# A decoder layer on one core: the block products of the feed-forward stage in another order, and three kinds of VectorE work (multiplications, two kinds of low halves) moved to GpSimd

## The chip, the cores and the metric

The kernel runs on one core of a Trainium2 chip. A core has five engines that work side by side, each through its own queue of instructions, in order: TensorE (PE in the profile, with its weight loads as PEld), VectorE (DVE), ScalarE (ACT), GpSimd (POOL) and SyncE (SP), which starts the transfers. They wait for each other by semaphores. The metric is the time of one execution on the device in microseconds; the median of three runs before the change is 1983.88 us (1983.19 to 1984.32).

## The reference

One inference step of a hybrid decoder layer for 1024 prompt tokens and 64 sample tokens. The part that the change touches is the feed-forward stage:

```python
x = x + mix @ lp["w_out"]
h = rms_norm(x, lp["norm_ffn"])
x = x + (jax.nn.silu(h @ lp["w_gate"]) * (h @ lp["w_up"])) @ lp["w_down"]
x = x + jax.nn.sigmoid(rms_norm(x, lp["norm_ple"]) @ lp["w_ple_gate"]) * (pe @ lp["w_ple_proj"])
```

All is fp32. The model width is 1024, the inner width D_FF is 2816. Ahead of it stand the combined input projection, a depthwise convolution, latent attention over the prompt and over paged caches, and the output projection.

## The kernel before

The stages follow each other: projections and convolution, attention over the prompt, attention over the cache pages, output projection with normalisation (to about 915 us), the feed-forward stage (about 915 to 1840 us), and a last stage with the per-layer embedding. The change lies in the feed-forward stage alone.

**How it is tiled.** The tokens are taken in two halves (`c` = 0 and 1 in the code): four prompt tiles with the 64 sample tokens, 576 columns, and then the other four prompt tiles, 512 columns. In each half the inner width is walked in 11 groups of 256 (`g`). A group has a gate unit (`u` = 0) and an up unit (`u` = 1). A unit multiplies a 256 by 1024 block of weights with the tokens; both are cut in two by two blocks, and seven products of blocks (numbers 0 to 6) with sums before and after do the work of eight. A product has 288 columns in the first half and 256 in the second.

**Precision.** Every operand is split into a high half, rounded to the fast format by ScalarE (names ending in `_hi`), and a low half, what is left of it, a subtraction (`_lo`). Each block is then three matmuls: high by high, low by high, high by low (lines 2254 to 2256). A product is 4 blocks deep, so 12 matmuls, and a unit 84.

**One group, engine by engine.** PE runs the gate unit, then the down products of the group before (`downs`), nine in the first half and eight in the second, then the up unit. The down products use two banks of PSUM (6 and 7) in turn: the third has to wait until DVE has added the first to the residual `x2`.

ScalarE makes the high halves of the weights of the next unit (`high_w`), of the down weights (`high_wd`) and of the activations (`high_a`), copies product 0 out of PSUM (`p_one`) and applies silu to the gate's four outputs.

DVE makes the low halves of the next unit's weights (`low_w`, line 1972, seven a unit), adds the products out of PSUM (`add`, line 2086, seven a unit), and in the up unit multiplies gate and up outputs (`mult`, line 2098, four) and makes the low halves of the activations (`low_a`, line 2105, four). The low halves of the down weights (`low_wd`, line 2074) stand two in the gate unit and two in the up unit. After the gate unit come the down additions (`down_add`, line 2160). Seven sums out of the products are numbered by their place in `sum_ready`; the gate's sums are written to `gate_s`, where the activations of the previous group stand until their low halves are made, so the first gate sum waits for `aT_ready` (line 2119).

POOL makes the four sums of weight blocks that three of the products need (`weight_sums`, lines 971 to 980): `w_diff` and a sum in place first, then `w_back`, then `w_rest`. The first waits until the previous unit's `w_diff` has been split (`w_split`), the last until the unit before is split wholly.

**What sets the order.** It is written out by hand in the code of each engine; the groups 1 to 9 are a hardware loop with the same body. SP loads the next weights when the low halves of those in the buffer are made.

## Time and profile before

| what | value |
|---|---|
| median of the runs | 1983.88 us |
| the profiled execution | 1979.52 us, its span 1977.7 us |
| PE busy | 1766.8 us, 89% of the span |
| DVE busy | 1398.0 us, 71% |
| ACT busy | 748.4 us, 38% |
| POOL busy | 646.2 us, 33% |
| mean granted clock of PE | 0.960 of full speed |

The busy shares are of the whole span. Consecutive operations on an engine overlap a little: an operation that is shown with 0.68 us may be followed by the next after 0.60. In the rows below a time of start is in microseconds from the start of the span, the number behind it how long the operation took (or the merged ones, with their count), and the brackets how long the engine sat idle before it and what ended the wait.

### The profile page before, as it was taken

How to read it: one execution, taken by the hardware profiler on the slowest of the kernel's cores; microseconds unless marked ns; L12 is line 12 of the kernel's file. 1: busy time of each engine (PE TensorE's matmuls, PEld its weight loads, DVE VectorE, ACT ScalarE, POOL GpSimd, SP SyncE). 2: the span in 40 equal slices, each digit the busy share in tenths (PEclk: the TensorE clock that was granted, in tenths of full speed). 3: DMA queues.
4: the chain of work that ended last, by engine and by line, in shares of the span. 5: the costliest groups of instructions: out<-in, count | busy, mean ns of one | idle time of the engine just before them, and what ended most of it. 6: DMA issues, size and time to landing. Idle time of an engine off the chain costs nothing.

```text
span 1977.7 us, 31498 instructions
## 1 busy us (share of the span) xinstructions
PE 1766.8 (89%) x10796; PEld 1533.6 (78%) x10796; DVE 1398.0 (71%) x2307; ACT 748.4 (38%) x1555; POOL 646.2 (33%) x437
## 2 busy tenths in 40 slices
PE   7999898999999998898899988998788998898998
PEld 7999776768888887677788877787687887787786
DVE  5467876766888887467767776667877677676643
ACT  5212455645443445334333332234333334334111
POOL 2205774205554555015323232222433233220000
PEclk9999999999999999998899998999899999999999
DMA  6210000012312221201221211321123213213011
GB/s 216 77 33 16 7 1 1 1 48 83 107 51 57 66 66 49 75 1 43 88 83 64 84 65 64 103 67 65 64 69 104 83 64 102 89 64 133 30 40 39
DMA packets 112122, 126.56 MB, mean 64 GB/s; under 512 B 25923, under 2 KB 98144, under 8 KB 112013
## 3 DMA queue, kind: packets, MB, share of 16 engines
q1 hardware_dynamic: 110019, 124.23, 19.6%
q8 instruction: 58, 0.95, 0.2%
q10 hardware_dynamic: 2002, 1.03, 0.2%
q14 instruction: 43, 0.35, 0.1%
HBM read 119.33 MB, written 6.26 MB: 64 GB/s over the span
## 4 chain that ended last, share of the span: by engine, by line
PE 54%; DVE 24%; issue 8%; ACT 5%; POOL 4%; SPq 3%; DMA 1%; DVEq 1%; ACTq 0%; POOLq 0%
PE ps L2254 14%; PE ps L2256 14%; PE ps L2255 14%; DVE w_lo L1972 5%; DVE arena L2086 3%; DVE gate_s L2098 2%; POOL stats L814 2%; ACT w_hi L1353 2%; PE ps L2663 2%; DVE t_lo L1967 1%; PE ps L2496 1%; DVE arena L1606 1%; PE ps L570 1%; SPq L672 1%; DVE arena L2160 1%
## 5 line engine op out<-in xcount | busy, mean ns | idle before, releaser
L2254 PE MATMUL ps<-t_hi,w_hi 128*128 128x288 f32 (+1 forms) x1232 | 361.9, 294 | 23.9 <-DVE gate_s L2086 17.0
L2256 PE MATMUL ps<-t_hi,w_lo 128*128 128x288 f32 (+1 forms) x1232 | 359.1, 292 | 0.0
L2255 PE MATMUL ps<-t_lo,w_hi 128*128 128x288 f32 (+1 forms) x1232 | 359.0, 291 | 0.0
L2254 PEld LDWEIGHTS ps<-t_hi,w_hi 128*128 128x128 f32 x1232 | 236.4, 192 | 30.5 <-issue 16.2
L2254 PE MATMUL ps<-wd_hi,a_hi 128*128 128x512 f32 x352 | 159.1, 452 | 92.2 <-DVE arena L2160 79.3
L2255 PEld LDWEIGHTS ps<-t_lo,w_hi 128*128 128x128 f32 x1232 | 236.4, 192 | 1.0
L2256 PEld LDWEIGHTS ps<-t_hi,w_lo 128*128 128x128 f32 x1232 | 236.1, 192 | 0.0
L2160 DVE TENSOR_TENSOR arena<-arena,ps 128x512 f32<-128x512 f32 x187 | 126.3, 686 | 149.2 <-PE ps L2256 136.7
L985 POOL TENSOR_TENSOR arena<-arena,mhalf 128x32 f32<-128x32 f32 x32 | 177.1, 5535 | 144.3 <-DVE arena L1985 144.3
L971 POOL TENSOR_TENSOR arena<-w_raw 128x512 f32<-128x512 f32 x44 | 69.3, 1576 | 459.8 <-DVE w_lo L1972 454.8
L2254 PEld LDWEIGHTS ps<-wd_hi,a_hi 128*128 128x128 f32 x352 | 75.4, 214 | 128.5 <-DVE arena L2160 90.0
L1972 DVE TENSOR_TENSOR w_lo<-w_raw,w_hi 128x512 fp32r<-128x512 f32 x176 | 139.7, 794 | 47.7 <-ACT w_hi L1353 47.3
L2254 PE MATMUL ps<-cw_hi,pT_hi 128*128 128x288 f32 x512 | 161.1, 315 | 10.1 <-DVE pT_lo L1887 9.4
L1606 DVE SCALAR_TENSOR_TENSOR arena<-arena,tapw 128x1024 f32<-128x1024 f32 x120 | 161.7, 1348 | 1.5
L2255 PE MATMUL ps<-wd_lo,a_hi 128*128 128x512 f32 x352 | 153.2, 435 | 0.0
L2256 PE MATMUL ps<-wd_hi,a_lo 128*128 128x512 f32 x352 | 152.5, 433 | 0.0
L2255 PE MATMUL ps<-cw_lo,pT_hi 128*128 128x288 f32 x512 | 150.9, 295 | 0.0
L2256 PE MATMUL ps<-cw_hi,pT_lo 128*128 128x288 f32 x512 | 150.9, 295 | 0.0
L1972 DVE TENSOR_TENSOR w_lo<-arena,w_hi 128x512 fp32r<-128x512 f32 x132 | 112.9, 855 | 27.4 <-ACT w_hi L1353 24.6
L1281 ACT ACTIVATE arena<-ps 128x512 f32<-128x512 f32 x128 | 76.6, 598 | 134.8 <-PE ps L2256 134.6
L1479 ACT ACTIVATE arena<-ps 128x288 f32<-128x288 f32 (+1 forms) x44 | 17.3, 394 | 289.7 <-PE ps L2256 288.9
L1353 ACT ACTIVATE w_hi<-w_raw 128x512 fp32r<-128x512 f32 x176 | 109.7, 624 | 26.1 <-PE ps L2256 23.9
(341 smaller groups left out, 4360.3 us busy)
## 6 DMA issues: line engine op xcount, KB each, us to landing
w_raw<-in_w_gate SPq DMA_DIRECT2D x22, 1024.0 KB, 5.4
w_raw<-in_w_up SPq DMA_DIRECT2D x22, 1024.0 KB, 5.9
arena<-in_cache_ckv SPq DMA_DIRECT2D x128, 128.0 KB, 2.0
w_uk<-in_w_down SPq DMA_DIRECT2D x22, 512.0 KB, 3.5
w_uv<-in_w_down SPq DMA_DIRECT2D x22, 512.0 KB, 4.4
arena<-in_x_prompt SPq DMA_DIRECT2D x16, 512.0 KB, 5.4
gw_raw<-in_w_in SPq DMA_DIRECT2D x8, 512.0 KB, 6.2
w_out<-in_w_out SPq DMA_DIRECT2D x1, 4096.0 KB, 13.3
```

The costliest lines, as they stand in the source:

```text
L814: return nc.gpsimd.tensor_tensor(out, ms, mhalf[0:ms.shape[0], 0:count], ALU.pow)
L971: nc.gpsimd.tensor_tensor(w_diff, w_part(u, 0), w_part(u, 4), ALU.subtract).then_inc(s_("w_pool"), 1)
L985: nc.gpsimd.tensor_tensor(rstd_k[:, 4 * q:4 * q + 4, :], ms_k[:, 4 * q:4 * q + 4, :], mhalf[:, 0:4 * NH].rearrange("p (g h) -> p g h", h=N ...
L1281: nc.scalar.activation(ksq[n % 2].rearrange("p (a n) -> p a n", a=2), ps[:, bank:bank + 2, kc], ACT.Square)
L1353: nc.scalar.activation(w_hi_r[q].rearrange("p (k c) -> p k c", c=P), w_part(u, q), ACT.Copy).then_inc(s_("w_hi_ready"), 1)
L1606: ins = nc.vector.scalar_tensor_tensor(y_of(c), glu[:, c, k:k + SEQ], tapw[:, c, k:k + 1], y_of(c), ALU.mult, ALU.add)
L1972: nc.vector.tensor_tensor(w_lo_r[q].rearrange("p (k c) -> p k c", c=P), w_part(u, q), w_hi[q].rearrange("p (k c) -> p k c", c=P), ALU.subt ...
L2086: nc.vector.tensor_tensor(out[:, 0:n], part[:, 0:n], ps[:, PRODUCT_BANK[u][product], 0:n], ALU.add).then_inc(s_("sum_ready"), 1)
L2160: nc.vector.tensor_tensor(d, d, ps[:, 6 + e % 2, :], ALU.add).then_inc(s_("dn_evac"), 1)
L2254: mm(out, left[0], right[0], start=start, stop=False)
L2255: mm(out, left[0], right[1], start=False, stop=False)
L2256: return mm(out, left[1], right[0], start=False, stop=stop)
```

## The change

Products. A unit's order on PE was 0, 3, 6, 1, 4, 2, 5 and is now 0, 3, 6, 2, 1, 4, 5; the banks of PSUM are given out anew, and the tables that say at which count a product or its split operand is done follow. ScalarE's high halves and DVE's low halves go in the new order.

DVE. `low_wd`, `mult` and `low_a` are gone from it. What is left of a unit are seven sums and seven low halves of weights, each sum standing after the low half that it leaves room for. The copies of the sample tokens' activations (`a_s`, first half) go to ScalarE.

POOL. It gets the three, beside `weight_sums`, which can now be called in parts: the first two sums, the third, the fourth. In a gate unit it does two low halves of down weights and the four weight sums of the gate unit of the next group; in an up unit two low halves, a multiplication, a low half, two multiplications, the first two weight sums, a multiplication, the third sum, three low halves, the fourth sum.

```diff
-DONE_AT = {0: 1, 3: 2, 6: 3, 1: 4, 4: 5, 2: 6, 5: 7}
-TOKEN_AT = {0: 1, 3: 2, 1: 3, 6: 4, 4: 5, 2: 6, 5: 7}
-PRODUCT_BANK = ({0: 0, 3: 1, 6: 2, 1: 3, 4: 4, 2: 5, 5: 1}, {0: 0, 3: 5, 6: 2, 1: 3, 4: 4, 2: 1, 5: 5})
+DONE_AT = {0: 1, 3: 2, 6: 3, 2: 4, 1: 5, 4: 6, 5: 7}
+TOKEN_AT = {0: 1, 3: 2, 1: 3, 6: 4, 2: 5, 4: 6, 5: 7}
+PRODUCT_BANK = ({0: 0, 3: 1, 6: 2, 2: 3, 1: 4, 4: 5, 5: 1}, {0: 0, 3: 3, 6: 2, 2: 1, 1: 4, 4: 5, 5: 3})
 OUT_AT = (((0, 0), 1), ((1, 0), 4), ((1, 1), 5), ((0, 1), 7))
 FFN_TILES = 5
...
-            def weight_sums(c, g, u):
+            def weight_sums(c, g, u, places):
 
                 done = unit_at(c, g, u)
                 pool.wait_ge(s_(f"gu_loaded{u}"), 16 * (g + GROUPS * c + 1))
                 first = isinstance(done, int) and done == 0
-                if first:
+                if 1 in places and first:
                     pool.wait_ge(s_("m_xT"), NT)
+                if 1 in places and not first:
+                    pool.wait_ge(s_("w_split"), PRODUCTS * (done - 1) + DONE_AT[1])
+                if 1 in places:
+                    nc.gpsimd.tensor_tensor(w_diff, w_part(u, 0), w_part(u, 4), ALU.subtract).then_inc(s_("w_pool"), 1)
+                    nc.gpsimd.tensor_tensor(w_part(u, 4), w_part(u, 4), w_part(u, 6), ALU.add).then_inc(s_("w_pool"), 1)
+                if 3 in places:
+                    pool.wait_ge(s_("w_pool"), w_sum(c, g, u, 2))
+                    nc.gpsimd.tensor_tensor(w_back, w_part(u, 4), w_part(u, 0), ALU.subtract).then_inc(s_("w_pool"), 1)
+                if 4 in places:
+                    pool.wait_ge(s_("w_pool"), w_sum(c, g, u, 3))
+                    if not first:
+                        pool.wait_ge(s_("w_split"), PRODUCTS * done)
+                    nc.gpsimd.tensor_tensor(w_rest, w_part(u, 3), w_back, ALU.subtract).then_inc(s_("w_pool"), 1)
+
+            def low_wd(c, g, pieces):
+                for j in pieces:
+                    pool.wait_ge(s_("wd_hi_ready"), 4 * (g + GROUPS * c) + j + 1)
+                    w = slice(j % 2 * HALF, (j % 2 + 1) * HALF)
+                    nc.gpsimd.tensor_tensor(wd_lo_r[:, j // 2, w], wd_raw[j // 2][:, w], wd_hi[:, j // 2, w], ALU.subtract).then_inc(s_("wd_split"), 1)
+
+            def mult(c, g, j):
+
+                n, (f, h), place = HALVES[c][1], *OUT_AT[j]
+                part = (c_sum, c_sum, p_three, p_two)[j]
+                pool.wait_ge(s_("sum_ready"), 7 * unit_at(c, g, 1) + place)
+                if j == 0:
+                    pool.wait_ge(s_("silu_ready"), 4 * (g + GROUPS * c) + 4)
+                out = gate_s[:, f, h * n:(h + 1) * n]
+                nc.gpsimd.tensor_tensor(out, out, part[:, 0:n], ALU.mult).then_inc(s_("glu_ready"), 1)
+
+            def low_a(c, g, j):
+                n, (f, h), _ = HALVES[c][1], *OUT_AT[j]
+                pool.wait_ge(s_("act_high"), 2 * NT + 4 * (g + GROUPS * c) + j + 1)
+                w = slice(h * n, (h + 1) * n)
+                nc.gpsimd.tensor_tensor(a_lo_r[f][:, w], gate_s[:, f, w], a_hi[f][:, w], ALU.subtract).then_inc(s_("aT_ready"), 1)
+
+            def gate_pool(wd, following):
+                if wd:
+                    low_wd(*wd, (2, 3))
+                if following:
+                    weight_sums(*following, (1, 3, 4))
+
+            def up_pool(c, g, pieces, following):
+
+                low_wd(c, g, pieces)
+                mult(c, g, 0)
+                low_a(c, g, 0)
+                mult(c, g, 1)
+                mult(c, g, 2)
+                if following:
+                    weight_sums(*following, (1,))
                 else:
-                    pool.wait_ge(s_("w_split"), PRODUCTS * (done - 1) + DONE_AT[1])
-                nc.gpsimd.tensor_tensor(w_diff, w_part(u, 0), w_part(u, 4), ALU.subtract).then_inc(s_("w_pool"), 1)
-                nc.gpsimd.tensor_tensor(w_part(u, 4), w_part(u, 4), w_part(u, 6), ALU.add).then_inc(s_("w_pool"), 1)
-                pool.wait_ge(s_("w_pool"), w_sum(c, g, u, 2))
-                if not first:
-                    pool.wait_ge(s_("w_split"), PRODUCTS * (done - 1) + DONE_AT[2])
-                nc.gpsimd.tensor_tensor(w_back, w_part(u, 4), w_part(u, 0), ALU.subtract).then_inc(s_("w_pool"), 1)
-                pool.wait_ge(s_("w_pool"), w_sum(c, g, u, 3))
-                if not first:
-                    pool.wait_ge(s_("w_split"), PRODUCTS * done)
-                nc.gpsimd.tensor_tensor(w_rest, w_part(u, 3), w_back, ALU.subtract).then_inc(s_("w_pool"), 1)
+                    low_a(c, g, 1)
+                mult(c, g, 3)
+                if following:
+                    weight_sums(*following, (3,))
+                    low_a(c, g, 1)
+                low_a(c, g, 2)
+                low_a(c, g, 3)
+                if following:
+                    weight_sums(*following, (4,))
...
-            with pool.Fori(1, GROUPS) as g:
-                weight_sums(0, g, 0)
-                weight_sums(0, g, 1)
-            weight_sums(1, 0, 0)
+            gate_pool(None, (0, 1, 0))
+            up_pool(0, 0, (0, 1), (0, 1, 1))
+            with pool.Fori(1, GROUPS - 1) as g:
+                gate_pool((0, g - 1), (0, g + 1, 0))
+                up_pool(0, g, (0, 1), (0, g + 1, 1))
+            gate_pool((0, GROUPS - 2), (1, 0, 0))
+            up_pool(0, GROUPS - 1, (0, 1, 2, 3), None)
...
+            weight_sums(1, 0, 1, (1, 3, 4))
+            gate_pool(None, (1, 1, 0))
+            up_pool(1, 0, (0, 1), (1, 1, 1))
+            with pool.Fori(1, GROUPS - 1) as g:
+                gate_pool((1, g - 1), (1, g + 1, 0))
...
+                        if j == 3 and c == 0:
+                            for s in range(2):
+                                nc.scalar.activation(a_s[s], gate_s[:, s, 2 * n - NS:2 * n], ACT.Copy)
                         nc.scalar.activation(a_hi_r[f][:, h * n:(h + 1) * n], gate_s[:, f, h * n:(h + 1) * n], ACT.Copy).then_inc(s_("act_high"), 1)
...
@@ -1489,14 +1550,15 @@
                 high(6)
                 if turn is not None:
                     scale_turn(turn)
+                high(2)
+                high_a(0)
                 high(1)
-                high_a(0)
+                silu(1)
                 high(4)
-                high(2)
-                for j in (1, 2):
-                    silu(j)
-                    high_a(j)
+                high_a(1)
+                silu(2)
                 high(5)
+                high_a(2)
                 silu(3)
                 high_a(3)
...
                 low(0)
-                if wd and len(wd[2]) != 2:
-                    low_wd(*wd)
-                elif wd:
-                    low_wd(*wd[0:2], wd[2][0:1])
                 if not (isinstance(k, int) and k == 0):
                     dve.wait_ge(s_("sum_ready"), 7 * k)
                     dve.wait_ge(s_("glu_ready"), NU + 4 * G)
                 if u == 0 and not first:
                     dve.wait_ge(s_("aT_ready"), 4 * G)
-                if u == 1:
-                    dve.wait_ge(s_("silu_ready"), 4 * G + 4)
                 dve.wait_ge(s_("part_copied"), k + 1)
                 add(out_of(0, c_sum), p_one, 3, 1, 0)
                 low(3)
-                mult(0, c_sum)
-                if wd and len(wd[2]) == 2:
-                    low_wd(*wd[0:2], wd[2][1:2])
                 if 0 in gains:
                     gain_h(*gains[0])
                 low(6)
-                low(1)
-                low_a(0)
-                low(4)
-                if 1 in gains:
-                    gain_h(*gains[1])
                 add(p_two, p_one, 2, 2, 0)
+                low(2)
                 add(p_three, p_two, 1, 3, 2)
                 if u:
                     dve.wait_ge(s_("glu_ready"), NU + 4 * G + 1)
                 add(out_of(1, c_sum), p_three, 6, 4, 3)
-                low(2)
+                low(1)
                 add(out_of(2, p_three), p_three, 4, 5, 4)
-                mult(1, c_sum)
                 add(p_two, p_two, 4, 6, 3)
-                mult(2, p_three)
+                if 1 in gains:
+                    gain_h(*gains[1])
+                low(4)
                 add(out_of(3, p_two), p_two, 5, 7, 6)
                 low(5)
-                mult(3, p_two)
-                if u == 1 and c == 0:
-                    dve.wait_ge(s_("glu_ready"), NU + 4 * G + 4)
-                    for f in range(2):
-                        ch.link(nc.vector.tensor_copy(a_s[f], gate_s[:, f, 2 * n - NS:2 * n]))
-                for j in (1, 2, 3):
-                    low_a(j)
...
@@ -2739,13 +2762,12 @@
                     pe.wait_ge(s_("x2_ready"), NT)
                 freed(4)
                 product(6)
+                freed(7)
+                product(2)
                 product(1)
-                freed(6)
-                product(4)
                 if len(turns) > 1:
                     turn_h(*turns[1])
-                freed(7)
-                product(2)
+                product(4)
                 pe.wait_ge(s_("sum_ready"), 7 * m + 1)
```

In the following rows of the program `wd_lo` are the low halves of the down weights, `w_raw1` the up weights, `gate_s` the gate outputs and then the activations, `a_lo` the low halves of the activations, `arena` mostly sums. First POOL, in the loop of the first half before the change: the sums of the gate unit and of the up unit.

```order
L971 TENSOR_TENSOR arena<-w_raw0 128x512
L972 TENSOR_TENSOR w_raw0<-w_raw0 128x4x128
...
L976 TENSOR_TENSOR arena<-w_raw0 128x512
...
L980 TENSOR_TENSOR arena<-w_raw0,arena 128x512
...
L971 TENSOR_TENSOR arena<-w_raw1 128x512
L972 TENSOR_TENSOR w_raw1<-w_raw1 128x4x128
...
L976 TENSOR_TENSOR arena<-w_raw1 128x512
...
L980 TENSOR_TENSOR arena<-w_raw1,arena 128x512
```

And POOL after the change in an up unit of the second half (group 0):

```order
L987 TENSOR_TENSOR wd_lo<-w_uk,wd_hi 128x512 x2
L997 TENSOR_TENSOR gate_s<-gate_s,arena 128x256
L1003 TENSOR_TENSOR a_lo<-gate_s,a_hi0 128x256
L997 TENSOR_TENSOR gate_s<-gate_s,arena 128x256 x2
L972 TENSOR_TENSOR arena<-w_raw1 128x512
L973 TENSOR_TENSOR w_raw1<-w_raw1 128x4x128
L997 TENSOR_TENSOR gate_s<-gate_s,arena 128x256
L976 TENSOR_TENSOR arena<-w_raw1 128x512
L1003 TENSOR_TENSOR a_lo<-gate_s,a_hi1 128x256 x2
L1003 TENSOR_TENSOR a_lo<-gate_s,a_hi0 128x256
L981 TENSOR_TENSOR arena<-w_raw1,arena 128x512
```

The multiplications and the low halves of the activations now stand among the weight sums of the next up unit, three of the low halves behind the third sum.

DVE before the change, in the gate unit of the last group, from the first low half after the first gate sum to the last one before the down additions:

```order
L1972 TENSOR_TENSOR w_lo3<-w_raw1,w_hi3 128x512
L2074 TENSOR_TENSOR wd_lo<-w_uv,wd_hi 128x512
L1972 TENSOR_TENSOR w_lo6<-w_raw1,w_hi6 128x512
L1972 TENSOR_TENSOR w_lo1<-arena,w_hi1 128x512
L1972 TENSOR_TENSOR w_lo4<-w_raw1,w_hi4 128x512
L2086 TENSOR_TENSOR arena<-arena,ps 128x256 x2
L2086 TENSOR_TENSOR gate_s<-arena,ps 128x256
L1972 TENSOR_TENSOR w_lo2<-arena,w_hi2 128x512
L2086 TENSOR_TENSOR gate_s<-arena,ps 128x256
L2086 TENSOR_TENSOR arena<-arena,ps 128x256
L2086 TENSOR_TENSOR gate_s<-arena,ps 128x256
L1972 TENSOR_TENSOR w_lo5<-arena,w_hi5 128x512
```

The same stretch of DVE after the change:

```order
L2034 TENSOR_TENSOR w_lo3<-w_raw1,w_hi3 128x512
L2034 TENSOR_TENSOR w_lo6<-w_raw1,w_hi6 128x512
L2143 TENSOR_TENSOR arena<-arena,ps 128x256
L2034 TENSOR_TENSOR w_lo2<-arena,w_hi2 128x512
L2143 TENSOR_TENSOR arena<-arena,ps 128x256
L2143 TENSOR_TENSOR gate_s<-arena,ps 128x256
L2034 TENSOR_TENSOR w_lo1<-arena,w_hi1 128x512
L2143 TENSOR_TENSOR gate_s<-arena,ps 128x256
L2143 TENSOR_TENSOR arena<-arena,ps 128x256
L2034 TENSOR_TENSOR w_lo4<-w_raw1,w_hi4 128x512
L2143 TENSOR_TENSOR gate_s<-arena,ps 128x256
L2034 TENSOR_TENSOR w_lo5<-arena,w_hi5 128x512
```

The low half of the down weights is gone, and sums and low halves alternate.

## Rows read from the trace of the kernel before

**Rows 1.** The page's costliest groups: busy us, mean ns, idle before, its end.

```profile
L2254 PE MATMUL ps<-wd_hi,a_hi 128*128 128x512 f32 x352 | 159.1, 452 | 92.2 <-DVE arena L2160 79.3
...
L2160 DVE TENSOR_TENSOR arena<-arena,ps 128x512 f32<-128x512 f32 x187 | 126.3, 686 | 149.2 <-PE ps L2256 136.7
```

**Rows 2.** Waits of PE, 970:1360 and 1420:1830: total us, times, longest.

```profile
PE ps L2254 <- DVE arena L2160: 35.1, 9, 3.9
...
PE ps L2254 <- DVE arena L2160: 40.0, 10, 4.0
PE ps L2254 <- DVE gate_s L2086: 10.1, 10, 2.2
```

**Rows 3.** PE in order of time, first half: start, us, operation, [idle before].

```profile
1042.71 0.30 PE L2254 MATMUL ps<-t_hi,w_hi 128*128 128x288 f32 x1
...
1052.67 0.40 PE L2254 MATMUL ps<-t_hi,w_hi 128*128 128x288 f32 x1 [0.23 <-DVE gate_s L2086]
...
1054.37 0.40 PE L2254 MATMUL ps<-wd_hi,a_hi 128*128 128x512 f32 x1
...
1061.23 0.80 PE L2254 MATMUL ps<-wd_hi,a_hi 128*128 128x512 f32 x1 [3.90 <-DVE arena L2160]
```

**Rows 4.** Timeline of DVE in the same group.

```profile
1052.10 0.45 DVE L2086 TENSOR_TENSOR gate_s<-arena,ps 128x288 f32<-128x288 f32 x1
...
1060.49 1.28 DVE L2160 TENSOR_TENSOR arena<-arena,ps 128x512 f32<-128x512 f32 x2
```

**Rows 5.** Stretches after that wait: PE, PEld, DVE, ACT, POOL busy, PEclk.

```profile
1061.00:1067.00 6.00, 5.77 (x14) 4.10 (x16) 1.71 (x4) 0.00 (x0) 0.92 (x1) 0.50 0.00 0
1067.00:1074.00 7.00, 7.00 (x30) 4.53 (x27) 3.20 (x5) 0.00 (x0) 0.00 (x0) 0.99 0.56 189
```

**Rows 6.** Timeline of PE in one group of the second half.

```profile
1531.53 0.79 PE L2254 MATMUL ps<-wd_hi,a_hi 128*128 128x512 f32 x1 [4.03 <-DVE arena L2160]
```

**Rows 7.** Timeline of DVE in the same group.

```profile
1522.49 0.41 DVE L2086 TENSOR_TENSOR gate_s<-arena,ps 128x256 f32<-128x256 f32 x1
...
1530.79 1.28 DVE L2160 TENSOR_TENSOR arena<-arena,ps 128x512 f32<-128x512 f32 x2
```

**Rows 8.** Groups of POOL by shape: count, busy us, mean ns, idle before.

```profile
L907 POOL TENSOR_TENSOR kT_lo<-arena,k_hi 96x1024 fp32r<-96x1024 f32 x6 | 14.2, 2366 | 59.1 <-ACT k_hi L1201 59.1
...
L922 POOL TENSOR_TENSOR cw_lo<-arena,cw_hi 128x128 fp32r<-128x128 f32 x8 | 3.6, 450 | 0.0
```

**Rows 9.** Timeline of POOL, weight sums in the first half.

```profile
997.83 1.44 POOL L971 TENSOR_TENSOR arena<-w_raw 128x512 f32<-128x512 f32 x1 [20.15 <-DVE w_lo L1972]
999.23 1.75 POOL L972 TENSOR_TENSOR w_raw<-w_raw 128x512 f32<-128x512 f32 x1
...
1014.89 1.27 POOL L972 TENSOR_TENSOR w_raw<-w_raw 128x512 f32<-128x512 f32 x1
```

**Rows 10.** Timeline of DVE, two stretches, subtractions beside those of POOL.

```profile
998.65 1.17 DVE L1972 TENSOR_TENSOR w_lo<-w_raw,w_hi 128x512 fp32r<-128x512 f32 x1 [0.53 <-ACT w_hi L1353]
...
1011.88 0.68 DVE L1972 TENSOR_TENSOR w_lo<-w_raw,w_hi 128x512 fp32r<-128x512 f32 x1
1012.48 0.68 DVE L1972 TENSOR_TENSOR w_lo<-arena,w_hi 128x512 fp32r<-128x512 f32 x1
...
1014.79 0.45 DVE L2086 TENSOR_TENSOR gate_s<-arena,ps 128x288 f32<-128x288 f32 x1
1015.16 1.55 DVE L1972 TENSOR_TENSOR w_lo<-arena,w_hi 128x512 fp32r<-128x512 f32 x1
...
1489.15 1.63 DVE L1972 TENSOR_TENSOR w_lo<-arena,w_hi 128x512 fp32r<-128x512 f32 x1
```

**Rows 11.** Groups of ScalarE (ACT): the high halves of the activations.

```profile
L1471 ACT ACTIVATE a_hi<-gate_s 128x288 fp32r<-128x288 f32 (+1 forms) x88 | 37.7, 429 | 117.4 <-DVE gate_s L2098 117.4
```

More of the change, by code:

```diff
@@ L1422, in _ @@
             high_w(0, 0, 0, 6)
-            high_w(0, 0, 0, 1)
-            for q in (4, 2, 5):
+            for q in (2, 4, 5):
                 high_tokens(0, q)
+                if q == 4:
+                    high_w(0, 0, 0, 1)
                 high_w(0, 0, 0, q)
@@ L1532, in _ @@
             unit_act(0, GROUPS - 1, 1, (1, 0, 0), wd=(0, GROUPS - 1, (0, 1, 2, 3)), turn=3)
-            for q in (0, 3, 1, 6, 4, 2, 5):
+            for q in (0, 3, 1, 6, 2, 4, 5):
                 high_tokens(1, q)
@@ L2060, in _ @@
             low_w(0, 0, 0, 6)
-            low_w(0, 0, 0, 1)
-            for q in (4, 2, 5):
+            for q in (2, 4, 5):
                 low_tokens(0, q)
+                if q == 4:
+                    low_w(0, 0, 0, 1)
                 low_w(0, 0, 0, q)
@@ L2162, in ffn_dve @@
             def ffn_dve(c, g, first=False):
-                unit_dve(c, g, 0, (c, g, 1), wd=None if first else (c, g - 1, (2, 3)))
+                unit_dve(c, g, 0, (c, g, 1))
                 if not first:
@@ L2202, in _ @@
             unit_dve(1, 0, 0, (1, 0, 1))
[L2203 removed]
+            unit_dve(1, 0, 1, (1, 1, 0))
             with ch.loop(GROUPS - 2, 0) as i:
@@ L2206, in _ @@
             nt_dve_mean(dve, "c", NT + 1, P, 0)
-            unit_dve(1, last, 0, (1, last, 1), wd=(1, last - 1, (2, 3)))
+            unit_dve(1, last, 0, (1, last, 1))
             nt_dve_scale(dve, "c", NT + 1, x2[:, END_TILES[0], :], P, 0, xn4)
@@ L2210, in _ @@
                 down_add(1, last - 1, e)
-            unit_dve(1, last, 1, None, wd=(1, last, (0, 1, 2, 3)))
+            unit_dve(1, last, 1, None)
             for e in range(DOWNS[1]):
```

44 lines of the change are left out of this document (13 added, 31 removed).

## The prediction

> **What bounds the kernel now.** I read the costliest groups first, then the waits of TensorE (PE), then one group of the feed-forward stage on each engine in order of time. In the list of groups the only large idle time of PE ahead of matmuls is 92.2 us in front of the down products, 79.3 of it ended by the VectorE (DVE) addition of line 2160, which empties the two banks of those products [rows 1]. The waits by stretch split it: nine waits of some 3.9 us in the first half of the tokens, ten of 4.0 in the second, so one in each of 19 groups [rows 2].
>
> One group of the first half shows why. PE begins the gate unit at 1042.71, its last product at 1052.67 after a wait of 0.23, the down products at 1054.37; it does two of them and then stands 3.90 us until 1061.23 [rows 3]. DVE adds its first gate sum only at 1052.10, that is 9.39 after the unit's start, and reaches the first down addition at 1060.49, another 8.39 later, working all the time [rows 4]. So the group's length is set by DVE: when the gate's sums may begin, and how long DVE is from there to the down additions. After the wait PE stands at the lower of its two clock levels, 0.50 of 2.4 GHz, and does 14 matmuls in 6 us where it does 30 in the next 7 [rows 5]; 14 at that rate take 3.3, so the wait costs 3.9 and at least some 1.7 to 2.5 more. In the second half the two DVE marks lie at 1522.49 and 1530.79, 8.30 apart, and PE waits until 1531.53 for 4.03 [rows 6, 7].
>
> **What the change does to DVE and GpSimd (POOL).** Per group it takes from DVE four low halves of down weights, four multiplications and four low halves of activations, and gives them to POOL. POOL then has 20 operations in a group instead of 8. A POOL operation of 128 columns takes 0.45, one of 1024 takes 2.37 [rows 8], so 2.14 ns a column: 1.27 for 512, as the row at 1014.89 has it [rows 9], 0.79 for 288 and 0.72 for 256. No row has a multiplication of 288 columns there; I take the same price for it, with 0.45 and 1.27 as its bounds.
>
> What decides is a second thing that rows show. DVE's subtractions read two operands from SBUF, and so does every POOL operation here. One such DVE operation alone takes 0.68 and starts the next 0.60 later (1011.88 and 1012.48) [rows 10]. Issued while POOL is at work it took 1.17 (998.65), 1.55 (1015.16) and 1.63 (1489.15), ending 0.55 after POOL's operation ended; POOL's next operation in turn took 1.75 instead of 1.27 (999.23), and one issued during a DVE subtraction 1.44 (997.83) [rows 9, 10]. The two engines take turns, whole operations at a time. A DVE addition with one operand in PSUM is not touched: 0.45 at 1014.79, in the middle of a POOL operation. The Trainium skill (SBUF — State Buffer, section Who interferes with whom) states it as a rule: a VectorE operation with two SBUF inputs and a GpSimd operation that reads SBUF exclude each other, and the second "fully blocks until the first finishes". The rows bear it out. By that rule alone a subtraction that arrives at random would wait half of 1.27, 0.64, where I take 0.75 from the rows below; the sum would be 10 us less, 2006 instead of 2016.
>
> **The chain after the change, first half.** Count from the gate unit's first matmul.
>
> The gate's first sum overwrites the activations, so line 2119 makes DVE wait until all four low halves of the previous group are done. Before, DVE had done them itself. Now they stand on POOL, behind the multiplications and behind the first three weight sums of the next up unit. A unit's product takes (1052.67 - 0.23 - 1042.71) / 6 = 1.62 and a unit 11.3 [rows 3]. In the new order product 1 is the fifth, so it ends 11.3 - 8.1 = 3.2 before the gate unit begins; DVE adds it and then product 6, 0.45 each and 0.1 for the dependence, and POOL can multiply output 1 from about -1.9. From there POOL has in its order two multiplications, two weight sums, a multiplication, a weight sum, three low halves: 6 x 0.79 + 3 x 1.27 = 8.55. Four DVE subtractions fall in that stretch (1, 4, 5 of the up unit, 0 of the gate unit) and take their turn at 0.5 each (1.75 - 1.27): 2.0. With 0.3 for hand-overs the last low half ends at -1.9 + 10.9 = 9.0. ScalarE's high half before it, and the two small copies that go to ScalarE (each at most the 0.43 of a 288-column one [rows 11]), lie beside the third weight sum of 1.27. So the gate's first sum stands at 9.0 instead of 9.39: 0.4 won, though DVE does 0.60 x 4 + 0.37 x 8 = 5.4 us less in a group (0.37 is 0.45 less the same overlap of 0.08).
>
> From the first sum to the first down addition DVE has seven additions and six subtractions: 7 x 0.37 + 0.45 for three dependences + 6 x 0.60 = 6.65, against 8.39 before. POOL is busy all through it: the fourth weight sum, two low halves of down weights, then three or four sums of the next group, at least 6 x 1.27 = 7.6 and more with the turns. Subtraction 1 is safe, since POOL's next sum waits for it; I let the other five meet a POOL operation, at 0.49 to 0.95 more than the 0.68 alone (1.17 and 1.63), and take the mean of the three rows (1.17, 1.55, 1.63), some 0.75: 3.75. That makes 10.4, so the first down addition comes at 19.4 instead of 17.78. **The group grows by 1.6 us.** Bounds: no turns at all, -1.9 + 8.55 + 0.3 + 6.65 = 13.6, 4.2 less than before; every one of the nine POOL operations lengthened by 0.48 and all six subtractions by 0.95, 11.3 + 12.3 = 23.6, 5.8 more.
>
> Second half, the same way with 256 columns: POOL 6 x 0.72 + 3 x 1.27 + 2.0 + 0.3 = 10.4 from about -1.65, so 8.8; before, the mark lies between 8.3 (9.39 by 256/288) and 9.4, in the middle 8.8 too. DVE then has 7 x 0.33 + 0.45 + 3.6 + 3.75 = 10.1 instead of 8.30. The group grows by 1.8.
>
> Other edits. The down products now wait for POOL's low halves of the weights: 9.0, the fourth sum and two low halves with turns, 5 us, so about 14 instead of 11.66. That wait of 2.5 is covered, since the down additions let PE go on at 20.1 (19.4 and the 0.74 from 1060.49 to 1061.23) and PE needs 2.8 for the two products ahead of it; without that cover it would cost 2.5. The loads of the next down weights wait for the same low halves on SP; they are needed a whole unit later and stay hidden. The new order of products lets DVE spread its additions; the products themselves cost the same, and the wait of 0.2 to 1.0 ahead of product 5 [rows 2, 3] lies ahead of the down wait, so it moves nothing. The clock falls after the wait as it does now; I leave that at no change. The first and last groups of each half I count at nothing, within 5 us either way.
>
> Sum: 9 x 1.6 + 10 x 1.8 = 32.4. The profiled execution took 1979.52 (its span 1977.7), the median of the runs 4.4 more. 1979.5 + 32.4 + 4.4 = **2016 us**, slower by 1.6%.
>
> A price on which the skill differs: the GPSIMD Engine Reference (Elementwise — side-by-side cycle accounting) has 2.6 cycles an element for a two-input tensor_tensor at 1.2 GHz. By estimate 288 columns then take 0.62 instead of 0.79, and the group would grow by 0.6 only, 1996. For 512 columns the page makes 1.11 and the row says 1.27, so I keep the row.
>
> **Rivals.**
> - *Turns are rare, and the change works as meant (faster).* If subtractions mostly slip between POOL's operations, DVE is relieved of 5.4 us and the wait shrinks. For it: the subtractions at 1011.88 and 1012.48 run undisturbed now. Against: they do because POOL then idles, with 8 operations a group; afterwards it has 20. With half the turns the down addition comes at 1.3 to 1.4 earlier than now, 19 x 1.35 = 26 less, and a shorter wait keeps part of the clock, up to 1.7 x 19 = 32 more: about 1940. It decides from where the turns cost less than 4.1 us of the 5.75 that I count. 20%.
> - *POOL's ring is longer still.* All turns at their upper bound, 5.8 us a group, would be 2094; half of that excess, or a second stretch at the low clock after the new wait for the down weights (1.7 x 19 = 32), gives 2048 to 2056. For it: POOL's twelve new operations stand in one queue in the order of the code, so one that waits holds all. Against: most of their inputs are early. 11%.
> - *Nothing moves.* What DVE sheds and what the turns cost cancel within 4 us, the 0.2% that runs of this kernel can tell from no change. 6%.
>
> The forecast itself, 1990 to 2046, has 63%. Slower by over 0.2%: 63 + 11 = 74%; faster 20%; same 6%. For 8 in 10 I leave out most of the upper rival and the far part of the faster one: 1966 to 2050.
>
> **What would show it.** In the changed kernel's profile the subtractions of weights on DVE should mean 1.1 to 1.3 us, against the 0.68 of one alone, POOL's weight sums 1.6 to 1.8, and POOL should be some 25 us busy in each group. DVE's first gate sum should wait for POOL's last low half, near 9 us into the gate unit; PE should wait twice before and within the down products, for POOL's low halves of the weights and again for the down additions. If those subtractions stay near 0.7, or the second wait is gone, I am wrong.

## The result and the profile after

The changed kernel takes 1973.52 us (median of 5 runs, 1967.09 to 1978.22) against 1983.88 beside it: ratio 0.9941, interval [0.9917, 0.9965]. It is faster by 0.6%, where 1.6% slower was forecast. The profiled execution took 1968.25, its span 1966.4, so 11.3 us less span than before.

From the page of the changed kernel, the costliest groups that answer to [rows 1], and the subtractions on DVE:

```profile
L2034 DVE TENSOR_TENSOR w_lo<-w_raw,w_hi 128x512 fp32r<-128x512 f32 x176 | 215.8, 1236 | 112.2 <-ACT w_hi L1410 108.6
...
L2277 PE MATMUL ps<-wd_hi,a_hi 128*128 128x512 f32 x352 | 158.4, 450 | 84.2 <-POOL wd_lo L987 40.3
...
L2034 DVE TENSOR_TENSOR w_lo<-arena,w_hi 128x512 fp32r<-128x512 f32 x132 | 141.0, 1068 | 2.9 <-ACT w_hi L1410 2.2
```

The subtractions mean 1.24 and 1.07 us, together 1.16, where 1.1 to 1.3 was forecast; POOL's weight sums mean 1.53, a little under the 1.6 to 1.8 forecast. The idle time of PE ahead of the down products went only from 92.2 to 84.2, but half of it now ends with POOL. The waits of PE in the two halves (total us, times, longest), as in [rows 2]:

```profile
PE ps L2277 <- POOL wd_lo L987: 17.1, 9, 2.2
PE ps L2277 <- DVE arena L2183: 15.7, 9, 1.8
```

```profile
PE ps L2277 <- POOL wd_lo L987: 23.2, 10, 2.5
PE ps L2277 <- DVE arena L2183: 15.7, 12, 3.0
```

One wait of 3.9 to 4.0 became two, mostly of 1.8 to 2.5 ahead of the down products and of 1.4 to 1.8 (once 3.0) behind the second of them. One group of the first half in order of time, PE, to be laid beside [rows 3]:

```profile
1165.48 0.30 PE L2277 MATMUL ps<-t_hi,w_hi 128*128 128x288 f32 x1
...
1178.62 0.49 PE L2277 MATMUL ps<-wd_hi,a_hi 128*128 128x512 f32 x1 [1.83 <-POOL wd_lo L987]
...
1179.65 0.40 PE L2278 MATMUL ps<-wd_lo,a_hi 128*128 128x512 f32 x1
...
1180.58 0.63 PE L2278 MATMUL ps<-wd_lo,a_hi 128*128 128x512 f32 x1
...
1184.70 0.50 PE L2277 MATMUL ps<-wd_hi,a_hi 128*128 128x512 f32 x1 [1.78 <-DVE arena L2183]
1185.03 0.40 PE L2278 MATMUL ps<-wd_lo,a_hi 128*128 128x512 f32 x1
```

The gate unit begins at 1165.48. The column after the start is the duration: 0.40 is a 512-column matmul at the high clock level, 0.63 one at the low level (they then follow each other 0.43 instead of 0.235 apart). Before, the low level lay behind the wait, where every matmul counts. Now it lies in the two products between the waits, and PE goes on at 1184.70 at the high level. Granted clock of the two stretches (last columns: PEclk, DMA share, GB/s), against the 0.50 of [rows 5]:

```profile
1180.00:1183.00 3.00, 2.92 (x8) 1.73 (x6) 3.00 (x6) 2.05 (x5) 2.47 (x2) 0.51 0.00 0
1183.00:1187.00 4.00, 2.30 (x10) 1.90 (x11) 2.84 (x4) 0.21 (x1) 3.40 (x3) 0.94 0.00 0
```

DVE in the same group, to be laid beside [rows 4]:

```profile
1173.94 0.46 DVE L2143 TENSOR_TENSOR gate_s<-arena,ps 128x288 f32<-128x288 f32 x1 [1.62 <-POOL a_lo L1003]
...
1182.66 1.39 DVE L2034 TENSOR_TENSOR w_lo<-arena,w_hi 128x512 fp32r<-128x512 f32 x1
1183.97 1.27 DVE L2183 TENSOR_TENSOR arena<-arena,ps 128x512 f32<-128x512 f32 x2
```

And POOL:

```profile
1163.62 1.96 POOL L997 TENSOR_TENSOR gate_s<-gate_s,arena 128x288 f32<-128x288 f32 x2 [0.38 <-DVE arena L2143]
...
1169.70 1.29 POOL L976 TENSOR_TENSOR arena<-w_raw 128x512 f32<-128x512 f32 x1
1170.96 2.80 POOL L1003 TENSOR_TENSOR a_lo<-gate_s,a_hi 128x288 fp32r<-128x288 f32 x3
...
1174.96 3.42 POOL L987 TENSOR_TENSOR wd_lo<-w_uv,wd_hi 128x512 fp32r<-128x512 f32 x2
```

DVE's first gate sum waits for POOL's last low half (8.5 us into the unit, forecast 9.0), the first down addition starts at 18.5 (forecast 19.4, before 17.8), and the two low halves of the down weights take 1.71 each with the turns. So the waits that were forecast are there, and DVE is later than before. The group is shorter all the same. The table counts from the gate unit's first matmul; medians over the eight or nine groups of the loop, in us. The lines of the order alone and of the changed kernel without its first wait belong to experiments below.

| | first gate sum | first down addition | PE goes on | from there to the next gate unit | group |
|---|---|---|---|---|---|
| first half: before | 9.39 | 17.79 | 18.52 | 23.3 | 41.8 |
| order alone | 8.88 | 17.12 | 17.85 | 23.2 | 41.0 |
| changed | 8.46 | 18.52 | 19.25 | 21.7 | 40.95 |
| changed, first wait taken away | 8.46 | 18.54 | 19.27 | 24.0 | 43.2 |
| second half: before | 9.03 | 17.32 | 18.06 | 20.0 | 38.0 |
| order alone | 8.52 | 16.62 | 17.35 | 20.0 | 37.3 |
| changed | 8.80 | 18.78 | 19.50 | 18.5 | 37.95 |
| changed, first wait taken away | 8.79 | 18.78 | 19.51 | 20.7 | 40.2 |

PE goes on 0.7 and 1.4 us later than before, and what follows is 1.5 us shorter. Over the loops the first half gained 9.4 us (327.7 instead of 337.0 for eight groups, counted here from down products to down products; three of these took 42.4 to 42.9 before, with a longer low stretch), the second half 0.3 in nine; the rest, 1.6, is in the groups outside the loops.

One group of the second half shows what the place of the low clock is worth. PE in an ordinary group and in the one that took 39.4 us instead of 37.95:

```profile
1631.13 0.79 PE L2277 MATMUL ps<-wd_hi,a_hi 128*128 128x512 f32 x1 [2.44 <-POOL wd_lo L987]
1631.72 0.63 PE L2278 MATMUL ps<-wd_lo,a_hi 128*128 128x512 f32 x1
...
1637.15 0.50 PE L2277 MATMUL ps<-wd_hi,a_hi 128*128 128x512 f32 x1 [1.65 <-DVE arena L2183]
1637.49 0.40 PE L2278 MATMUL ps<-wd_lo,a_hi 128*128 128x512 f32 x1
```

```profile
1669.07 0.49 PE L2277 MATMUL ps<-wd_hi,a_hi 128*128 128x512 f32 x1 [2.44 <-POOL wd_lo L987]
1669.40 0.39 PE L2278 MATMUL ps<-wd_lo,a_hi 128*128 128x512 f32 x1
...
1675.07 0.80 PE L2277 MATMUL ps<-wd_hi,a_hi 128*128 128x512 f32 x1 [2.96 <-DVE arena L2183]
1675.66 0.63 PE L2278 MATMUL ps<-wd_lo,a_hi 128*128 128x512 f32 x1
```

Same first wait, same moment at which PE goes on (19.5 into the unit). Where the clock falls between the waits, nothing is lost; where it stays up and falls behind the second, seven matmuls at the low level cost 1.5 us. In 17 of the 18 groups of the loops it fell between the waits.

### The profile page after: what moved, and what is told of

Same layout as the page of the kernel before. It is cut to its first block, busy times and chain, and to the rows that moved or that the text cites. A ratio compares the mean times of both kernels' runs of the same rounds, so it can differ in the third digit from the quotient of the medians.

```text
span 1966.4 us, 31466 instructions
## 1 busy us (share of the span) xinstructions
PE 1766.3 (90%) x10796; PEld 1530.1 (78%) x10796; DVE 1343.4 (68%) x2021; ACT 751.9 (38%) x1577; POOL 955.3 (49%) x701
## 4 chain that ended last, share of the span: by engine, by line
PE 37%; POOL 23%; issue 21%; DVE 11%; ACT 4%; SPq 3%; DMA 1%; POOLq 0%; DVEq 0%; ACTq 0%
PE ps L2277 9%; PE ps L2279 8%; PE ps L2278 8%; POOL wd_lo L987 4%; POOL w_raw L973 3%; POOL gate_s L997 3%; POOL arena L976 2%; POOL arena L972 2%; POOL arena L981 2%; POOL stats L814 2%; PE ps L2686 2%; POOL a_lo L1003 2%; PE ps L2519 1%; DVE arena L1668 1%; PE ps L570 1%
## 5 line engine op out<-in xcount | busy, mean ns | idle before, releaser
L2034 DVE TENSOR_TENSOR w_lo<-w_raw,w_hi 128x512 fp32r<-128x512 f32 x176 | 215.8, 1236 | 112.2 <-ACT w_hi L1410 108.6
L2277 PE MATMUL ps<-wd_hi,a_hi 128*128 128x512 f32 x352 | 158.4, 450 | 84.2 <-POOL wd_lo L987 40.3
L987 POOL TENSOR_TENSOR wd_lo<-w_uk,wd_hi 128x512 fp32r<-128x512 f32 x44 | 66.5, 1527 | 225.4 <-ACT wd_hi L1501 225.4
L2034 DVE TENSOR_TENSOR w_lo<-arena,w_hi 128x512 fp32r<-128x512 f32 x132 | 141.0, 1068 | 2.9 <-ACT w_hi L1410 2.2
```

What stands on the lines that cost most here:

```text
L987: nc.gpsimd.tensor_tensor(wd_lo_r[:, j // 2, w], wd_raw[j // 2][:, w], wd_hi[:, j // 2, w], ALU.subtract).then_inc(s_("wd_split"), 1)
L2034: nc.vector.tensor_tensor(w_lo_r[q].rearrange("p (k c) -> p k c", c=P), w_part(u, q), w_hi[q].rearrange("p (k c) -> p k c", c=P), ALU.subt ...
L2277: mm(out, left[0], right[0], start=start, stop=False)
```

## The experiments

Theory A: the change moved the low clock under cover, that is into work whose end PE would wait for anyway, by a first wait that PE did not have before. Theory B: the gain is that of the new order of products and of a lighter DVE. Each result below is the median time, the ratio to the kernel before, run beside it, and the 95% interval of the ratio.

**A wait added to the kernel before.**

```diff
             def downs(c, g, end=False, hold=None):
+                if hold is not None:
+                    pe.wait_ge(s_("sum_ready"), 7 * hold + 2)
```

> The kernel before, with one wait more on PE: in the loops' groups the down products start only when DVE has made the second sum of the gate unit (about 13.3 us into the unit instead of 11.7), which is where they start in the changed kernel. Nothing else is moved. Theory A (the low clock is hidden): the two products ahead of the wait for the down additions now run at the low clock, inside a time that PE would wait anyway, and what follows runs at full clock; the group gets about 1.5 us shorter, the kernel some 18 x 1.5 = 27 us faster, about 1957 us. Theory B (the gain of the change comes from the new order of products and the lighter DVE): the added wait is covered by the one behind it, so no change, 1980 to 1988 us; or the low clock only starts earlier and lasts as long, then slower by up to 1 us a group.

1966.16 us, ratio 0.9919 [0.99, 0.9939]: an added wait, with nothing taken away, makes the kernel faster by 16 us, not by the 27 expected. Two neighbouring groups tell why only half:

```profile
1221.05 0.49 PE L2254 MATMUL ps<-wd_hi,a_hi 128*128 128x512 f32 x1 [1.73 <-DVE arena L2086]
...
1226.01 0.61 PE L2254 MATMUL ps<-wd_hi,a_hi 128*128 128x512 f32 x1 [1.91 <-DVE arena L2160]
1226.42 0.63 PE L2255 MATMUL ps<-wd_lo,a_hi 128*128 128x512 f32 x1
```

```profile
1262.88 0.49 PE L2254 MATMUL ps<-wd_hi,a_hi 128*128 128x512 f32 x1 [1.76 <-DVE arena L2086]
...
1264.42 0.63 PE L2256 MATMUL ps<-wd_hi,a_lo 128*128 128x512 f32 x1
...
1267.81 0.50 PE L2254 MATMUL ps<-wd_hi,a_hi 128*128 128x512 f32 x1 [0.33 <-DVE arena L2160]
1268.15 0.39 PE L2255 MATMUL ps<-wd_lo,a_hi 128*128 128x512 f32 x1
```

With a wait of 1.7 to 1.9 the low stretch lies between the waits in 4 of the 18 groups, behind both in 11, and 3 have none in the down products; the mean group of the loops got shorter by 1.1 and 0.65 us.

**The first wait taken out of the changed kernel.**

```diff
-                pe.wait_ge(s_("wd_split"), 4 * (g + GROUPS * c + 1))
+                pe.wait_ge(s_("wd_hi_ready"), 4 * (g + GROUPS * c + 1))
+                pe.wait_ge(s_("wd_split"), 4 * (g + GROUPS * c) + 2)
...
-                                            (wd_hi_r[:, s, w], wd_lo_r[:, s, w])
+                                            (wd_hi_r[:, s, w], wd_lo_r[:, 0, w])
```

> The changed kernel without its first wait: PE's down products use the first two low halves of the down weights in place of the last two, so they need not wait for POOL's last two (these are still made, with the same instructions; the output is off by that). Theory A: the products start 1.9 to 2.4 us earlier at full clock, the wait for the down additions grows to about 5 us and the low clock lies behind it, in the open; each group gets some 1.5 us longer, the kernel about 28 us slower than the changed one, 2000 us. Theory B (the wait costs what it is long): the kernel gets faster by up to 1.9 to 2.4 us a group, 40 us, or stays where it is (the end is set by DVE).

2003.64 us, ratio 1.0121 [1.0095, 1.0147], 30 us slower than the changed kernel by the medians, 36 by the ratios (1.0121 against 0.9941); 28 were expected. PE starts the down products at once and at the high level, stands 5.16 and then runs at the low level in the open:

```profile
1185.20 0.39 PE L2277 MATMUL ps<-wd_hi,a_hi 128*128 128x512 f32 x1
...
1193.32 0.79 PE L2277 MATMUL ps<-wd_hi,a_hi 128*128 128x512 f32 x1 [5.16 <-DVE arena L2183]
1193.91 0.63 PE L2278 MATMUL ps<-wd_lo,a_hi 128*128 128x512 f32 x1
```

DVE's marks are those of the changed kernel (table). Behind the longer wait the low stretch is longer too, 10 matmuls in the mean of the 18 groups (6 to 14), against 8.4 (6 to 13) behind the wait of 3.9 in the kernel before. These two runs rule out that a wait costs its length, and carry theory A.

**DVE's and POOL's order in the changed kernel, one step each.** In the first, one low half behind the second down addition; in the second, the third weight sum behind the low halves of the activations.

```diff
-                add(out_of(3, p_two), p_two, 5, 7, 6)
-                low(5)
+                add(out_of(3, p_two), p_two, 5, 7, 6)
+                if tail:
+                    low(5)
...
                         down_add(c, g - 1, e)
+                        if e == 1:
+                            low_w(c, g, 1, 5)
```

> The changed kernel with one low half of the up weights (product 5's, the last ahead of the down additions on DVE) moved behind the second down addition, in the loops' groups. If DVE's stretch from the first gate sum to the first down addition sets the end of the second wait, that wait falls from 1.4 to 1.8 us to nearly nothing and the group gets shorter by 1.2 to 1.4 us less what of the low clock comes into the open: 10 to 24 us faster than the changed kernel, 1950 to 1963 us. If PE's pace is set elsewhere (low halves for the up unit, POOL), no change.

1944.47 us, 0.9812 [0.9791, 0.9834]. The first down addition comes at 17.22 and 17.42, 1.3 earlier, and the groups take 39.65 and 36.6. That is 26 us faster than the changed kernel by the ratios, a little more than the 10 to 24 expected: hardly any of the low clock came into the open.

```diff
                 if following:
-                    weight_sums(*following, (3,))
                     low_a(c, g, 1)
...
-                    weight_sums(*following, (4,))
+                    weight_sums(*following, (3, 4))
```

> The changed kernel with POOL's third weight sum of the up unit behind the three low halves of the activations instead of ahead of them. If DVE's first gate sum is set by POOL's queue, it comes 1.3 us earlier (7.2 us into the gate unit instead of 8.5), and the first down addition by 0.7 to 1.3; the wait for POOL's low halves of the down weights stays or shifts by less than 0.5. 10 to 22 us faster than the changed kernel, 1951 to 1964 us. If the activations' multiplications or high halves set that time, no change.

1956.2 us, 0.9873 [0.9856, 0.9889], as expected. The first gate sum comes at 7.06 and 7.37 (1.4 earlier), the down addition 1.0 earlier, and the wait for the low halves of the down weights ends 0.5 later. So the chain of POOL's queue, first gate sum, DVE's stretch and down addition is what bounds the group, as the prediction had it, in the first half: the group takes 39.9, 1.0 less. In six of the nine groups of the second half it takes 37.55, only 0.4 less, and another end decides. The first wait has grown to 3.8 to 4.1 us in all nine:

```profile
PE ps L2276 <- POOL wd_lo L987: 33.2, 9, 4.0
```

In those six groups both products behind it, all 12 matmuls, run at the low level, and PE goes on only at 19.2 into the unit, 0.7 after the down addition has made way. So the cover has an end: what of the low stretch outlasts the second wait is paid for.

**The order of products alone.** Multiplications, low halves and copies go back to DVE, and POOL keeps its weight sums. What is left of the change is the new order of the products, with that of the high halves on ScalarE and of the low halves and sums on DVE:

```diff
-                low_wd(c, g, pieces)
-                mult(c, g, 0)
-                low_a(c, g, 0)
...
+                if following:
+                    weight_sums(*following, (1, 3, 4))
```

> One part of the change alone: the new order of products with its banks and counts on all engines, while the multiplications, both kinds of low halves and the two small copies stay on DVE (placed between the sums as they were). If the gain of the change comes from the order, this has it too: 1966 to 1974 us, with PE's up and gate units at 22.5 us together instead of 23.0 and its one wait ahead of the third down product at 3.5 to 4 us. If it comes from the two waits that the move to POOL makes (theory A), this stays within 5 us of the kernel before, 1976 to 1986 us.

1963.67 us, 0.9916 [0.9892, 0.994], a little less than the 1966 to 1974 expected for this case: the order has a gain of its own, and theory B is right in part, for the order; the lighter DVE is not in this kernel. PE still waits once, with the low clock behind:

```profile
1181.42 0.40 PE L2297 MATMUL ps<-wd_hi,a_hi 128*128 128x512 f32 x1
...
1188.11 0.79 PE L2297 MATMUL ps<-wd_hi,a_hi 128*128 128x512 f32 x1 [3.74 <-DVE arena L2203]
```

But the wait ahead of product 5 is nearly gone (second half, now once 0.3 where [rows 2] have 10.1 in ten; the changed kernel, whose first gate sum waits for POOL, still has 8.9 in ten):

```profile
PE ps L2297 <- DVE gate_s L2129: 0.3, 1, 0.3
```

and all of DVE's marks come 0.5 to 0.7 earlier (table). Both again, beside each other:

> The order alone again (multiplications and low halves on DVE), beside the changed kernel. 1960 to 1970 us: 4 to 10 us faster than the changed kernel if the move to POOL costs what the groups show; equal within 3 us if the gain is in the move as much as in the order.

> The changed kernel itself, beside the order alone on the same chip in the same rounds, to compare the two. 1965 to 1980 us. If the move to POOL costs what the groups show (0.6 us in each group of the second half, nothing in the first), it is 4 to 10 us slower than the order alone.

Order alone 1963.83, 0.9905 [0.9891, 0.9919]; changed kernel 1971.22, 0.9944 [0.9928, 0.996]. So the order brings 17 to 19 us, and the move to POOL takes back 7 to 8. The clock did in both as in the first traces: in the repeat of the changed kernel it fell between the waits in 17 of 18 groups, in that of the order alone behind the one wait in all 18. No run parts the order on PE from the interleaving of sums and low halves on DVE.

**A wait added to the order alone.** As the first experiment, from the fourth gate sum:

```diff
+                if hold is not None:
+                    pe.wait_ge(s_("sum_ready"), 7 * hold + 4)
```

> The new order of products with everything left on DVE, and one wait more on PE: down products start only when DVE has made the fourth sum of the gate unit, about 13.1 us into it in the first half and 12.6 in the second, instead of 11.2 and 10.6. The first down addition stays at 17.1 and 16.6. Theory A: the low clock that lies at 17.9 to 21.2 moves into the two products ahead of the wait for the down additions, and a group gets 1.3 to 1.5 us shorter where it does so: 1937 us if in all of the 18 groups, 1950 if in half. If a wait only ever costs or is covered, no change: 1960 to 1968 us.

1935.97 us, 0.9772 [0.9752, 0.9792], 28 us faster than without the wait. In 8 of the 18 groups the clock falls between the waits, as here, and in the other 10 the down products have no low stretch at all:

```profile
1136.00 0.64 PE L2297 MATMUL ps<-wd_hi,a_hi 128*128 128x512 f32 x1 [2.04 <-DVE gate_s L2129]
...
1140.51 0.50 PE L2297 MATMUL ps<-wd_hi,a_hi 128*128 128x512 f32 x1
1140.85 0.39 PE L2298 MATMUL ps<-wd_lo,a_hi 128*128 128x512 f32 x1
```

**The price of POOL's work.**

```diff
+                few = slice(0, 4 if isinstance(g, int) else 1)
...
-                    nc.gpsimd.tensor_tensor(w_diff, w_part(u, 0), w_part(u, 4), ALU.subtract)
+                    nc.gpsimd.tensor_tensor(w_diff[:, few], w_part(u, 0)[:, few], w_part(u, 4)[:, few], ALU.subtract)
```

> The changed kernel with POOL's weight sums in the loops' groups made on 128 of 512 columns (three quarters of them left out, so the weights of three products are off); the same instructions and waits. This prices POOL's queue and the turns. If they set the group's length: POOL's last low half of the activations ends 2 to 3 us earlier in the gate unit, the subtractions on DVE fall from a mean of 1.24 and 1.07 us to 0.75 to 0.95, the stretch from the first gate sum to the first down addition from 10.0 to 7.3 to 8.5, both waits of PE go, and the group falls from 41.0 to some 36.5: 1880 to 1905 us. If the turns are no matter, the subtractions keep their length and the time falls by no more than 25 us.

1902.06 us, 0.9602 [0.9587, 0.9618]: the last low half comes 2.5 earlier, the stretch to the down addition takes 8.65 instead of 10.06, and the groups 37.1 and 34.0. POOL's queue and the turns do set the group's length. Narrow sums shorten the queue and the turns together and do not part them, and two things did not come as expected. The subtractions whose first operand is a sum fell from 1.07 to 0.78, but those of the weights as loaded kept their 1.24. And only the first wait of PE is gone (but for the first group of each loop); the second stays, 1.2 us in the first half and 2.7 in the second. PE's waits there, with those behind the loop's end:

```profile
PE ps L2278 <- DVE arena L2184: 25.9, 11, 3.1
```

Behind those 2.7 us, in eight groups of the second half, the clock fell in one.

**The sums first.** On DVE, five low halves of weights go from between the gate sums to between the down additions; POOL makes the low halves of the activations and of the down weights ahead of its third and fourth weight sum. Of the diff, DVE's part:

```diff
                     for e in range(DOWNS[c]):
                         down_add(c, g - 1, e)
+                        for at, q in ((0, 6), (1, 2), (2, 1), (3, 4), (4, 5)):
+                            if at == e:
+                                low_w(c, g, 1, q)
```

> The changed kernel in another order, same instructions. DVE makes the low halves of products 6, 2, 1, 4 and 5 for the up unit one behind each of the first five down additions, so nothing but sums stands between its first gate sum and the first down addition; POOL makes the three low halves of the activations and then the last two low halves of the down weights before the third and fourth weight sum. In the loops' groups only. Expected: first down addition at some 12 us into the gate unit, no wait for it and none for POOL's low halves, no low clock in the down products; the group at 35 to 36.5 us and 32.8 to 34: 1865 to 1900 us. If DVE or POOL merely run late somewhere else (low halves for the up unit), PE waits there, and the time is 1920 us or more.

1871.81 us, 0.9445 [0.9421, 0.947], faster than both kernels. On DVE, in a group whose gate unit starts at 1137.41, nothing but sums and one low half stands between the first gate sum and the first down addition, and DVE waits for PE there:

```profile
1144.48 0.44 DVE L2141 TENSOR_TENSOR gate_s<-arena,ps 128x288 f32<-128x288 f32 x1
1144.84 1.42 DVE L2032 TENSOR_TENSOR w_lo<-w_raw,w_hi 128x512 fp32r<-128x512 f32 x1
...
1150.15 0.69 DVE L2181 TENSOR_TENSOR arena<-arena,ps 128x512 f32<-128x512 f32 x1 [0.83 <-PE ps L2281]
1150.76 0.69 DVE L2032 TENSOR_TENSOR w_lo<-w_raw,w_hi 128x512 fp32r<-128x512 f32 x1
1151.55 0.69 DVE L2181 TENSOR_TENSOR arena<-arena,ps 128x512 f32<-128x512 f32 x1
```

Low halves and down additions then alternate, at 0.69 each until POOL is at work again. The groups take 35.55 and 32.1, and in 17 of the 18 groups of the loops the down products have no low clock left. The same on the kernel before:

> The kernel before with the same idea on DVE alone, nothing moved to POOL: low halves of products 6, 1, 4, 2 and 5 behind the first five down additions, in the loops' groups. First down addition at some 12.5 us into the gate unit instead of 17.8; the wait of 3.9 to 4.0 us and the low clock behind it go. Expected group 36 to 37 us and 33 to 34.5, 1875 to 1905 us: within 15 us of the changed kernel in that order, if the move to POOL is worth little once the order on DVE is right; 20 us or more behind it, if DVE needs the relief.

1893.95 us, 0.9556 [0.9531, 0.9582], 87 us faster than the kernel before. By what was expected, 22 us behind would mean that DVE needs the relief. But the order of products differs too; with it, and all on DVE:

> The new order of products with everything left on DVE (as the run with the order alone), and the low halves of products 6, 2, 1, 4 and 5 for the up unit behind the first five down additions. It differs from the changed kernel in that order on DVE by the move to POOL alone. If the move to POOL is of use once PE no longer waits for the down additions, this is 10 us or more slower than that kernel's 1872: 1882 to 1895 us. If the order of products made the 22 us between the two earlier runs of this kind, it is within 6 us of it, 1866 to 1878 us.

1873.06 us, 0.9445 [0.9427, 0.9463]: the same as with the move, within some 6 us. The 22 us are the order's; the move to POOL is worth nothing there that these runs could tell.

## Why the prediction was wrong

It had the sign wrong by two steps, and most of the mechanism right.

**The step that failed most: "The clock falls after the wait as it does now; I leave that at no change."** The prediction saw the new wait for POOL's low halves and called it covered. Its upper rival did put a low stretch behind that wait, but as a second one, a cost of 32 us; that it would stand in place of the one behind the down additions, under cover, was in no term. It falls into the two covered products. The stretch from PE's going on to the next gate unit shrank from 23.3 to 21.7 and from 20.0 to 18.5: 1.5 us in 18 groups, some 27 us (31 as a sum over the groups, since five of them had 11 to 13 low matmuls before). Taking the wait out costs as much again (30 to 36 us), adding one to two other kernels brings a part of it or all (16 and 28 us). That is shown by the runs.

**The second: the order of products "moves nothing".** Only PE's wait ahead of product 5 was weighed, not when DVE gets its sums. Alone, the order brings 17 to 19 us. In its kernel the first gate sum comes 0.5 earlier and the stretch to the down addition is shorter by 0.2, by the medians some 12 us in 18 groups. Some 4 more lie in the low stretches of the first half, which were 11 or 12 matmuls long in four groups before and are 7 or 8 in all of them there; why, stays open.

**The third, smaller: the chain on POOL.** The first gate sum was put at 9.0 and 8.8; it came at 8.46 and 8.80. From the second multiplication to the last low half of the activations POOL was forecast to take 10.9 us in the first half, 2.3 of it turns and hand-overs; it took 10.1. In the second half it took 9.7 instead of 10.4, but began at -1.1 instead of -1.65, so that the 8.80 is right by two misses that cancel: luck.

Two slips of the working change nothing in the sum: product 1's end at -3.2 and the two additions make -2.2 by the prediction's own terms, where it writes -1.9 (the row shows -1.86), and half the turns would win 1.3 us in the first half but 1.1 in the second, not 1.3 to 1.4.

**What held.** DVE's stretch from first gate sum to first down addition was forecast to grow by 2.0 and 1.8 us by turns; it grew by 1.66 and 1.67 (8.40 to 10.06, 8.31 to 9.98), and additions out of PSUM kept their 0.45 beside POOL (1173.94 above). Against the order alone PE goes on 1.4 and 2.15 us later, 9 x 1.4 + 10 x 2.15 = 34 us, close to the forecast sum of 32.4. Less some 27 for the clock that leaves 7, about the loss that the two kernels show beside each other; less the order's 17 to 19 it makes a gain of 10 to 12, where 11 was measured. The low halves of the down weights were ready at 13 instead of 14, and POOL was busy 25.7 us in the group of 41, forecast at some 25. The faster rival (turns rare, DVE relieved) did not happen either: the time fell with DVE later than before.

Not settled: what decides whether a wait of 1.7 to 2.7 us is followed by the low level, and how soon. Among like groups some fall and some do not.

## What to carry to other kernels

When an engine waits and its clock falls behind the wait, price the wait with the low stretch after it, and ask of every new wait ahead of it whether it moves that stretch under cover: two waits of 1.8 can cost less than one of 3.9. Before moving work to another engine, look at what stands in the queue between the event that all wait for and the release: here low halves that the next unit needs lay ahead of the down additions that PE waited for, and in three kernels their place was worth 87 to 100 us (in the changed one with POOL's order), the move nothing. And a reordering that "costs the same" on one engine must be followed to when its results reach the next.

## What the runs showed of the hardware

A wait can pay. The kernel before got faster by 0.8% from one added wait of 1.7 to 1.9 us a group, and the order alone by 1.3% from one of 2.0 to 2.2 (0.9772 against 0.9905).

The low level lasts 6 to 8 matmuls of 512 columns in most groups, up to 14 in some. It lay behind the one wait in all 18 groups of the loops where that was 3.7 to 4.0 us long (the kernel before, the order alone; once 2.7). With two waits it depends on the kernel: it lay between them in 17 of 18 groups of the changed kernel (first wait 1.8 to 2.5, once 1.2), in 8 of 18 of the order alone with an added wait (2.0 to 2.2, once 0.9; the other 10 had none), and in only 4 of 18 of the kernel before with an added wait (1.7 to 1.9; 11 had it behind the second). With narrow sums, one wait of 2.7 us was followed by it in one group of eight.

DVE's subtractions of two operands in SBUF mean 1.16 us beside a POOL that is busy 63 to 66% of a group, against 0.68 alone; DVE's additions with one operand in PSUM keep their 0.45.
